# Seven-product units of the down projection one place forward

## The diff under test

The units with seven products in dw00, dw01 and dw10 become 1, 3, 5 and 7 in place of 2, 4, 6 and 8. With them the forms move to pairs 1, 3, 5 and 7 of each half, and the differences to one unit earlier. The sums of the four banks move from the slot of unit 9 to that of unit 8.

```diff
-    ("dw00", 9): ["dw00_sums"], ("dw01", 9): ["dw01_sums"], ("dw10", 9): ["dw10_sums"],
+    ("dw00", 8): ["dw00_sums"], ("dw01", 8): ["dw01_sums"], ("dw10", 8): ["dw10_sums"],
...
-SEVEN = (2, 4, 6, 8)
+SEVEN = (1, 3, 5, 7)
 PAIRS = {"h1": (1, 3, 5), "mg": (3, 5), "ac": SEVEN}
```

## The computation

```python
def conv_ffn(h, w_up, conv_w, conv_b, w_down):
    hid = h @ w_up                              # 256 x 2048 by 2048 x 11264
    hid = causal depthwise conv of width 3 over time (hid) + conv_b
    gate, up = split(hid, 2)                    # 5632 features each
    return (gelu(gate) * up) @ w_down           # 256 x 5632 by 5632 x 2048
```

## Where the time went without the edit

| | |
|---|---|
| runs | 2039.8, 2039.89, 2040.57 us (median 2039.89) |
| profiled execution | 2040.56 us, span 2038.5 us |
| TensorE busy | 2029.9 us |
| VectorE busy | 1589.4 us |
| ScalarE busy | 1028.4 us |
| DMA | 397.95 MB, mean 195 GB/s |

### Profiler output for the unedited kernel

The page is one execution under the profiler, slowest core; times in us unless marked ns, Lnnn a source line. Parts: engine busy times, 40 slices in busy tenths (PEclk is TensorE's granted clock), DMA queues, the critical chain, the costliest instruction groups (busy, mean ns, idle before and its releaser), DMA issues.

```text
span 2038.5 us, 25810 instructions
## 1 busy us (share of the span) xinstructions
PE 2029.9 (100%) x10324; PEld 1728.8 (85%) x10324; DVE 1589.4 (78%) x1949; ACT 1028.4 (50%) x1029; POOL 16.0 (1%) x34
## 2 busy tenths in 40 slices
PE   9999999999999999999999999999999999999999
PEld 7888888888888888888888888888888888888887
DVE  5778586779775777678988987888886778987776
ACT  6555353455654555565545554454554434444642
POOL 0000000000000000000000000000000000000000
PEclk9999999999999999999999999999999999999999
DMA  9666656446566675465655666565567554554462
GB/s 328 215 200 206 186 182 213 168 159 206 185 210 229 232 258 190 152 215 166 207 195 183 201 206 200 173 206 181 190 213 243 185 179 140 191 172 151 139 248 104
DMA packets 255335, 397.95 MB, mean 195 GB/s; under 512 B 18944, under 2 KB 166448, under 8 KB 253552
## 3 DMA queue, kind: packets, MB, share of 16 engines
q1 hardware_dynamic: 251088, 375.28, 56.0%
q0 software_dynamic: 3408, 18.92, 2.5%
q10 hardware_dynamic: 720, 2.11, 0.3%
HBM read 392.09 MB, written 4.19 MB: 194 GB/s over the span
## 4 chain that ended last, share of the span: by engine, by line
PE 93%; DVE 2%; DMA 2%; ACT 1%; issue 1%; SPq 0%; DVEq 0%; ACTq 0%
PE ps L747 85%; PE pm L747 7%; DMA raw<-in_w_in 2%; PE pm L750 1%; DVE wl L1956 1%; ACT wh L1339 1%; DVE cv L1964 0%; DVE ybT L1964 0%; DVE vs L1956 0%; DVE up L2141 0%; DVE uT L2141 0%; ACT junk L1359 0%; DVE xt L1964 0%; ACT L1339 0%; ACT cv L1339 0%
## 5 line engine op out<-in xcount | busy, mean ns | idle before, releaser
L1956 DVE TENSOR_TENSOR wl<-raw,wh 128x2048 fp32r<-128x2048 f32 (+2 forms) x384 | 781.6, 2054 | 194.6 <-ACT wh L1339 149.4
L1339 ACT ACTIVATE wh<-raw 128x2048 fp32r<-128x2048 f32 (+1 forms) x357 | 664.3, 1874 | 331.8 <-PE ps L747 275.1
L747 PE MATMUL ps<-xt,wh 128*128 128x512 f32 (+2 forms) x2224 | 518.3, 389 | 0.3 <-ACT wh L1339 0.2
L747 PEld LDWEIGHTS ps<-xt,wh 128*128 128x128 f32 (+1 forms) x2224 | 410.2, 188 | 82.9 <-ACT wh L1339 0.7
L747 PE MATMUL ps<-wh,xt 128*128 128x512 f32 x1888 | 459.4, 391 | 1.4 <-ACT wh L1339 1.3
L747 PEld LDWEIGHTS ps<-wh,xt 128*128 128x128 f32 x1888 | 351.9, 188 | 75.1 <-issue 1.5
L747 PEld LDWEIGHTS ps<-xt,wl 128*128 128x128 f32 x2192 | 272.8, 192 | 5.7
L747 PE MATMUL ps<-xt,wl 128*128 128x256 f32 x2192 | 274.7, 283 | 0.0
L747 PE MATMUL ps<-wl,xt 128*128 128x512 f32 x944 | 242.2, 389 | 0.4 <-DVE wl L1956 0.4
L747 PEld LDWEIGHTS ps<-wl,xt 128*128 128x128 f32 x944 | 176.9, 188 | 38.2 <-DVE wl L1956 1.6
L1339 ACT ACTIVATE cv<-up,vt 128x256 f32<-128x256 f32 x88 | 52.5, 601 | 221.1 <-DVE up L1956 221.1
(11 more groups left out here) (512 smaller groups left out, 1868.4 us busy)
## 6 DMA issues: line engine op xcount, KB each, us to landing
raw<-in_w_in SPq DMA_DIRECT2D x146, 1024.0 KB, 5.1
raw<-in_ffn_w_up SPq DMA_DIRECT2D x84, 1024.0 KB, 5.2
raw<-in_ffn_w_down SPq DMA_DIRECT2D x43, 1024.0 KB, 5.1
raw<-in_w_out SPq DMA_DIRECT2D x32, 1024.0 KB, 5.1
raw<-in_w_proj_b SPq DMA_DIRECT2D x16, 1024.0 KB, 5.1
raw<-in_w_proj_a SPq DMA_DIRECT2D x8, 1024.0 KB, 5.2
raw<-in_xa_wk SPq DMA_DIRECT2D x4, 1024.0 KB, 5.8
raw<-in_xa_wq SPq DMA_DIRECT2D x4, 1024.0 KB, 5.1
```

The source lines that it names most:

```text
L747: return p.matmul(out, l, r, start=start, stop=stop, skip_group_check=share)
L1339: return a.activation(out, in_, func, bias=bias, scale=scale)
L1956: return v.tensor_tensor(out, a, b, op)
```

## Measured

The kernel needs nearly the same time, 0.32% more.

The changed kernel takes 2046.08 us (median of 7 runs, 2045.65 to 2047.60) against 2039.89 us; the ratio is 1.0032, with a 95% interval of 1.0021 to 1.0043: a small loss, clear of the noise. The forecast was 2045.7 us.

What follows compares the result with a forecast made beforehand. TensorE, busy nearly throughout, was taken to bound the kernel, so only new waits count: 2.11 (dw00) + 2.13 (dw10) + 1.59 (forms) = 5.83 us on 2039.89 gives 2045.7 us, range 2041.5 to 2048.5.

Steps and rivals of the forecast that it cites:

- What bounds: Whole kernel: TensorE busy 2029.9 of 2038.5 us, matmul count unchanged, so only its work or new waits move the end.
- Start of dw00 and dw10: Unit 1 of each: TensorE waits on dif_h, then dif_l, whose products start 2.11 and 2.13 us late.
- Forms: Up groups: forms made for the second pair cost 1.59 us in the first half, nothing in the second.
- (a): Up groups, first half: high part of uu0_2's second unit, behind the forms' high part on ScalarE, 0.68 us late.
- (b): Up groups, first half: high part of ug0_3's first unit, behind the reduction; 1.59 us late in all, (a) included.
- dw01: Start of dw01: no activations stand ahead, so the move costs nothing, with 2.1 us of cover.
- sums: Bank sums one unit earlier: TensorE waits for none of it today, so nothing is won; cost nothing.
- weight DMAs: SyncE's queue holds unit 4's weights until unit 1's differences are formed; they still arrive before TensorE needs them, cost nothing.
- kept copy: Copy of x2 the forms overwrite: lands by 912.8, long before 935, so the wait moved 22 us earlier costs nothing.
- Restart: Six waits: resumed products find weights loaded, no cost; otherwise about 0.1 us each, a sum of 6.4 in place of 5.8.
- Clock: Clock taken unchanged; rival, chance 0.03: it falls behind one of six waits, 5.46 us per unit, 2051.2 for one unit.
- Spreading stall: Rival, chance 0.06: later seven-product units of dw00 and dw10 stall too, one us each, adding 6 us: 2051.7.

Runs made afterwards that it cites:

- e3: Kernel before with only dw10 moved (units 1, 3, 5, 7, its forms and sums), first half as before: 2042.06 us, ratio 1.0012.
- e1: Kernel before with only each group's first seven-product unit moved (units 1, 4, 6, 8), sums left in unit 9: 2046.58 us, ratio 1.0034.
- e2: Changed kernel with the bank sums put back into unit 9: 2047.33 us, ratio 1.0035 against the kernel before.
- e4: Kernel before with only dw00 and dw01 moved, dw10 as before: 2043.75 us, ratio 1.0021.
- e6: Changed kernel with unit 1's differences in dw00 and dw10 made ahead of the convolution and acl: 2042.49 us, ratio 1.0013 against the kernel before.
- e7: As e6, with the first half's second-pair forms made behind the seventh pair: 2040.53 us, ratio 1.0004 against the kernel before.
- e5: Kernel before, also making forms for the first half's second up pair that no product reads: 2041.33 us against 2039.75, ratio 1.0008.
- e9: As e7, but only the first unit moved (units 1, 4, 6, 8), sums in unit 9: 2039.77 us against 2039.73, ratio 0.9999.
- e8: As e7, with a fifth seven-product unit per group (units 1, 3, 5, 7, 9), sums in unit 10: 2045.30 us, ratio 1.0030 against the kernel before.

## Afterwards

### Why the prediction was right

*What bounds.* Right: no matmul was saved, no wait behind the first mark was removed, and the time is what TensorE newly waits for, with what follows those waits. The 8.6 us were not all waiting spread over the span: the list of waits of the kernel before names 4.7 us, most of it in the first 50, and 3.6 lie behind TensorE's last product.

*Start of dw00 and dw10.* The dif_l products were forecast 2.11 and 2.13 us late; they are 2.09 late in dw00 and 2.10 in dw10 (the ninth plain product of unit 1 starts at 1493.10 there; five paces on is 1494.24, the row says 1496.34). The steps hold one by one: the shorter low part lets the reduction start 1123.35 - 1121.60 = 1.75 us behind it (1.74 forecast), the differences start 0.73 behind acl, and the second dif_l brings no further wait. (The list of waits gives 1.29 and 0.37 us, less than the lateness, since the matmul before a wait is drawn 0.39 us long where the pace is 0.2275.) e3 and e1 put the whole of one stall, with its restart, at 2.24 and 2.26 us.

*Forms.* 1.59 forecast, 1.66 to 1.70 measured in the six kernels that have them in that place; (a) and (b) appear where they were put, at 936.85 and 945.33. From start to start TensorE is 0.65 late at the first (16 products behind 932.56 are 936.20) and 1.55 late at the second (12.77 us behind the first mark in place of 11.22), for 0.68 and 1.59 forecast. The second half costs nothing, as said.

*dw01, sums, weight DMAs, kept copy.* Nothing, as forecast: e2 puts the sums back without a gain, e4 has no stall in dw01, TensorE waits for no weight tile in the down groups, and ScalarE makes the second pair's forms at 934.37 with no idle time ahead of them.

*Restart.* My sum took it at nothing, and this term was mis-sized. Behind a wait the first matmul lasts 0.50 in place of 0.39 us and the next starts 0.33 on, in place of 0.2275: some 0.1 us. The alternative charged it at all six waits and came to 6.4 us. Measured are 1.66 + 2.26 + 2.29 = 6.2 us, since the restart shows only behind the last wait of each of the three places (1.55, 2.11 in e1 and 2.10 us of lateness grow to 1.66, 2.26 and 2.29): the second wait of a pair ends when the other engine has finished, however TensorE came through the first. The weight loads show what my sum had wrong: it took them as done when the wait ends. In the kernel before, the load for the first dif_h product runs 0.22 us ahead of that product (1135.22); in the changed kernel it is held by the same wait as the product, which starts at 1132.21:

```profile
1135.00 0.19 PEld L747 LDWEIGHTS pm<-dif_h_dw,form_h 128*128 128x128 f32 x1
...
1132.20 0.19 PEld L747 LDWEIGHTS pm<-dif_h_dw,form_h 128*128 128x128 f32 x1 [1.71 <-ACT dif_h_dw L1339]
```

The first row is from the kernel before. The Trainium skill (TensorE: Matmul & The Clock Gate, "Architectural detail: the array is 16x 32x32, not 1x 128x128") says that TensorE can pull weight loads ahead of matmuls in flight. The first row agrees; the second, with 1.71 us of idle time ahead of the load, shows that this did not carry a load past the wait.

*Clock.* Here the reasoning was too sure. I argued from two waits in the kernel before that the clock would hold, and gave the fall 0.03, with a price of a whole unit at half speed, 5.46 us. It does fall, in two of the changed kernel's seven executions, and costs 1.53 us. The fall in dw00 came behind waits of 1.29 and 0.37 us, so no long idle stretch was needed, and the same waits in dw10 did not bring it. The Trainium skill (same page, "What's actually happening") says that idleness lowers the clock. The trace agrees with it in dw00 and not in dw10. That the median met the forecast is luck in this one part: e2, with the same stretches between marks, had the fall in three of five executions, and its median is 2047.33.

*Spreading stall.* Not in the changed kernel: unit 3 runs without a wait there. It appears at 0.4 us a group in e6 and e7, where acl stands behind the differences, and only at unit 3.

### What to carry to other kernels

When a unit with extra operands is moved forward, count the time from the last producer that shares its engine to the first use, not the busy share of the engine: VectorE was 78% busy, and 1.3 us of cover were all there was. A place at which a helper engine has not yet caught up takes no extra work, even where the same work is free later (in e7 at 1041 us, in place of 934). And cut two traces at the same marks: stretches with the same work agreed within 0.05 us, where the medians of two kernels with the same stretches (the changed one and e2) lay 1.25 apart.

### What was not expected of the hardware

The granted clock can fall behind a pair of waits of 1.29 and 0.37 us with four matmuls between them, and does so in some executions of the same kernel and not in others: the profiled ones show it in dw00 for the changed kernel, e2 and e4, in dw10 for e1, and nowhere for e3. The fall cost 1.5 to 1.6 us (e1's dw10 against the changed kernel's: 133.53 - 131.94 = 1.59).

The mean granted clock is known for every execution, not only for the profiled ones. Where it is 0.999, as in the profiled execution of the changed kernel, the time stands in an upper heap, without an exception:

```
kernel           pairs of     executions   of these      median at   median
                 waits in dw               below 1.00    1.00        below
changed kernel   2            7            2             2045.96     2047.53
e1               2            5            2             2046.04     2047.60
e2               2            5            3             2046.10     2047.71
e3               1            11           2             2041.99     2043.46
e4               1            11           3             2043.66     2045.24
e5, e6, e7, e9   0            44           0
```

The heaps lie 1.5 to 1.6 us apart, the price of one fall. No execution of e5, e6, e7 and e9, which lack the pair, had it, though e5 and e6 have waits of 0.3 to 0.7 us near 937 and 945; nor had any of the 64 of the kernel before that ran beside the experiments. The mean does not tell in which of two places it fell, and what decides it in one execution stays open. A single wait of 0.97 us, near 1610 and 1617, was not followed by it in any of the eleven profiles, nor was e8's wait of 1.12 us; e8's wait of 3.22 us was.
